# Attention side work reordered in the mixing stage and the second block, and part of it given to GpSimd

### Which function is being tuned?

```python
proj = rms_norm(x, mix_norm_g[l]) @ w_mix_in[l]           # twice: layers 0 and 1
p_rwkv = proj[..., :RWKV_PROJ]
q_m, k_m, v_m = jnp.split(proj[..., RWKV_PROJ:], 3, axis=-1)
y_moba = moba_attention(q_m, k_m, v_m, rel_bias)
...
x = rms_norm(x, final_norm_g)                             # end of the first block
h = rmsnorm(x, norm1_w[l]) * (1.0 + scale1) + shift1      # second block
proj = h @ w_in[l]
(q_m, k_m, v_m, o_m, i_pre, f_pre, q_d, k_d, v_d, g_m, g_d) = jnp.split(proj, split_idx, axis=-1)
qk = jax.nn.silu(causal_conv(jnp.concatenate([q_m, k_m], axis=-1), conv_w[l], conv_b[l]))
...
hm = mlstm_chunkwise(qh, kh, vh, log_i, log_f).astype(x.dtype)
...
qd = partial_rope(rmsnorm(qd, q_norm_w[l]), positions)
kd = partial_rope(rmsnorm(kd, k_norm_w[l]), positions)
hd = diff_attention(qd, kd, vd, lam)
```

### What does the change do?

In the mixing stage chunk banks 3 and up change places; value products of a pair are issued in the middle of the next chunk, except for the last pair; the square roots of the norm stand ahead of the weight rounding, and one weight subtraction stands behind two drains. In the second block GpSimd gets the convolutions of query blocks 2 and 3, the sums of decay row and mask, and the products of rope with the cosine; rope pairs come one per chunk in chunks 11 to 14, with alternating banks; several VectorE steps move ahead of the weight subtraction; and the two square roots of the first norms are taken at once, with `eps` put into the second one's weights.

```diff
         def chunk_bank(c):
-            return ps[:, c if c < 3 else c % 2, :].rearrange("p (m n) -> p m n", m=2)
+            return ps[:, c if c < 3 else (c + 1) % 2, :].rearrange("p (m n) -> p m n", m=2)
...
                 if c >= 3:
-                    sig, k = chunk_taken(0 if c == 4 else c - 2)
+                    sig, k = chunk_taken(c - 3 if c < 5 else c - 2)
...
                     if m and 0 <= c - FIRST_TICK - 2 < MAPS:
+                        if c - FIRST_TICK - 2 in (2, 4, 6):
+                            do_values((c - FIRST_TICK - 4) // 2)
                         do_transposes(c - FIRST_TICK - 2)
...
-                if 0 <= i - 2 and i % 2:
-                    do_values((i - 2) // 2)
+                if c == n - 1:
+                    do_values(MAPS // 2 - 1)
...
-                if c + ways < n:
+                if c + ways < n and c != 1:
                     weights.subtract(dve, c + ways)
...
                     drain(0)
                     drain(1)
+                    weights.subtract(dve, c + ways)
                     mix(0)
...
+                if c == 1:
+                    act.wait_ge(summed.sem, summed.at(1))
+                    A(r_tok[:, :], ps[:, TURN, S:S + TT], ACT.Sqrt, bias=core.param("eps"), scale=1.0 / D)
+                    A(rs[:, :], ps[:, TURN, 0:S], ACT.Sqrt, bias=core.param("eps"), scale=1.0 / D).then_inc(rooted.sem, 1)
                 if c + ways < n:
                     weights.round(act, c + ways)
...
-                if 0 <= i - 2:
-                    take_values(i - 2)
+                if 0 <= i - 3:
+                    take_values(i - 3)
+                if c == n - 1:
+                    take_values(MAPS - 1)
...
         @block.gpsimd
         def _(pool):
+            tt = nc.gpsimd.tensor_tensor
+
+            def cosines(p):
+                pool.wait_ge(partner.sem, partner.at(p + 1))
+                if p == 0:
+                    pool.wait_ge(turning.sem, turning.at(1))
+                for block_i in pairs_of[p]:
+                    ins = tt(qkd[:, block_i, :], qkd[:, block_i, :], cos[:, :], ALU.mult)
+                ins.then_inc(turned_by_cos.sem, 1)
+
+            def convolve_queries():
+                w = core.param("conv_w_2")
+                tap = lambda j: w[:, 8 * j + 2:8 * j + 4].unsqueeze(2).to_broadcast([P, 2, S])
+                src, acc, term = qkm[:, 2:4, :], h[:, 4:6, :], h[:, 6:8, :]
+                tt(acc, src[:, :, 0:S], tap(0), ALU.mult).then_inc(pool_step.sem, 1)
+                for j in range(1, 4):
+                    tt(term, src[:, :, j:j + S], tap(j), ALU.mult).then_inc(pool_step.sem, 1)
+                    pool.wait_ge(pool_step.sem, pool_step.at(2 * j))
+                    if j < 3:
+                        tt(acc, acc, term, ALU.add).then_inc(pool_step.sem, 1)
+                        pool.wait_ge(pool_step.sem, pool_step.at(2 * j + 1))
+                    else:
+                        tt(src[:, :, 0:S], acc, term, ALU.add).then_inc(pool_convolved.sem, 1)
+
             pool.wait_ge(modulated.sem, modulated.at(1))
             nc.gpsimd.dma_start(b.route[:, :], route).then_inc(b.route_loaded.sem, 16)
+            pool.wait_ge(qk_summed.sem, qk_summed.at(1))
+            pool.wait_ge(by_vector.sem, by_vector.at(4))
+            convolve_queries()
+            pool.wait_ge(a_taken.sem, a_taken.at(1))
+            for i in range(M_MAPS):
+                if i >= 2:
+                    pool.wait_ge(turned.sem, turned.at(i - 1))
+                for qt, at, keys in map_tiles(i):
+                    ins = tt(probs[:, i % 2, at:at + keys], a_all[:, i, 0:keys], core.const("causal")[:, S - keys:S], ALU.add)
+                ins.then_inc(m_fronted.sem, 1)
+                if i == 1:
+                    cosines(0)
+                    cosines(1)
+            cosines(2)
+            cosines(3)
...
+                    if m == 1 and c == HEAD_SPREAD:
+                        pe.wait_ge(fronted.sem, fronted.at(MAPS - M_MAPS))
+                        head_spreads(0)
...
                 elif c == 10:
                     pe.wait_ge(qk_normed.sem, qk_normed.at(4))
                     turn_pair(0)
+                    turn_pair(1)
                 elif c == 12:
                     pe.wait_ge(roped.sem, roped.at(1))
-                    turn_pair(1)
-                elif c == 14:
+                    turn_pair(2)
+                elif c == 13:
                     pe.wait_ge(roped.sem, roped.at(2))
-                    turn_pair(2)
+                    turn_pair(3)
...
                 drain(c)
-                if c == BR_M - 1:
+                if c == 7:
+                    dve.wait_ge(gate_spread.sem, gate_spread.at(1))
+                    for j in range(2):
+                        ins = nc.vector.tensor_copy(a_all[:, 2 * j:2 * j + 2, :].rearrange("p h t -> p (h t)"),
+                                                    ps[:, SCORE + j, :])
+                    ins.then_inc(a_taken.sem, 1)
+                    dve.wait_ge(a_taken.sem, a_taken.at(1))
+                elif 11 <= c < 15:
+                    rope_pair(c - 11)
+                elif c == 20:
+                    norm_m()
+                elif c == BR_M - 1:
                     split_y(0)
+                if M_MAPS <= i < MAPS:
+                    front(i)
                 weights.subtract(dve, c + ways)
...
             nc.scalar.activation(ts[:, 0, :], ps[:, TURN:TURN + 2, 0], ACT.Sqrt, bias=core.param("eps"),
+                                 scale=1.0 / D)
+            act.wait_ge(weighted.sem, weighted.at(3))
+            nc.scalar.activation(ts[:, 1, :], ps[:, TURN:TURN + 2, 1], ACT.Sqrt, bias=ts[:, 3, 0:1],
                                  scale=1.0 / D).then_inc(rooted.sem, 1)
-            act.wait_ge(second_mean.sem, second_mean.at(1))
-            nc.scalar.activation(ts[:, 1, :], ts[:, 2, :], ACT.Sqrt, bias=core.param("eps"), scale=1.0 / D).then_inc(rooted.sem, 1)
```

More of the change, by code:

```diff
@@ L1139, in _ @@
                     exponent(i)
-                if 0 <= i - 2:
-                    take_values(i - 2)
+                if 0 <= i - 3:
+                    take_values(i - 3)
+                if c == n - 1:
+                    take_values(MAPS - 1)
                 if c == 1:
-                    act.wait_ge(summed.sem, summed.at(1))
-                    A(r_tok[:, :], ps[:, TURN, S:S + TT], ACT.Sqrt, bias=core.param("eps"), scale=1.0 / D)
-                    A(rs[:, :], ps[:, TURN, 0:S], ACT.Sqrt, bias=core.param("eps"), scale=1.0 / D).then_inc(rooted.sem, 1)
                     keep_share(0)
@@ L2636, in second_stage @@
     SCORE, TURN, VALUE, E0, E1 = 2, 4, 5, 6, 7
-    GATE_SPREAD = 7
+    GATE_SPREAD, HEAD_SPREAD = 7, 20
     pairs_of = [(0, 4), (1, 5), (2, 6), (3, 7)]
@@ L2641, in second_stage @@
     squared = core.sig("squared", 4)
-    weighted = core.sig("square_weights_ready", 2)
+    weighted = core.sig("square_weights_ready", 3)
     summed = core.sig("squares_summed", 1)
-    rooted = core.sig("mean_square_rooted", 2)
-    second_mean = core.sig("second_mean_square_ready", 1)
+    rooted = core.sig("mean_square_rooted", 1)
     on_diagonal = core.sig("token_scales_on_diagonal", 2)
@@ L2659, in second_stage @@
     turning = core.sig("rope_tables_ready", 1)
+    pool_step = core.sig("gpsimd_conv_step", 6)
     by_vector = core.sig("product_taken_by_vector", 6)
@@ L2669, in second_stage @@
     roped = core.sig("rope_done", 4)
-    convolved = core.sig("conv_done", KB)
+    convolved = core.sig("conv_done_by_vector", 6)
+    pool_convolved = core.sig("conv_done_by_gpsimd", 1)
+    turned_by_cos = core.sig("rope_cosine_done", 4)
+    m_fronted = core.sig("decay_exponents_ready", M_MAPS)
     conv_ready = core.sig("conv_ready", KB)
     scored = core.sig("scores_ready", 8)
-    fronted = core.sig("exponents_ready", MAPS)
+    fronted = core.sig("exponents_ready", MAPS - M_MAPS)
     exped = core.sig("exp_ready", MAPS)
@@ L2822, in branch_unit @@
                 elif u == 2:
-                    pe.wait_ge(fronted.sem, fronted.at(MAPS))
+                    pe.wait_ge(fronted.sem, fronted.at(MAPS - M_MAPS))
                 elif u >= 4:
@@ L2874, in score_pair @@
                 if pair:
-                    pe.wait_ge(fronted.sem, fronted.at(M_MAPS + 2 * pair))
+                    pe.wait_ge(fronted.sem, fronted.at(2 * pair))
                 else:
@@ L2934, in turn_pair @@
                 for i, block_i in enumerate(pairs_of[p]):
-                    ins = nc.tensor.matmul(ps[:, E0, i * S:(i + 1) * S], core.const("rope_turn"), qkd[:, block_i, :],
+                    ins = nc.tensor.matmul(ps[:, E0 + p % 2, i * S:(i + 1) * S], core.const("rope_turn"), qkd[:, block_i, :],
                                            start=True, stop=True)
                 ins.then_inc(partner.sem, 1)
-            pe.wait_ge(weighted.sem, weighted.at(2))
+            pe.wait_ge(weighted.sem, weighted.at(3))
             for k in range(KB):
@@ L2965, in _ @@
```

(62 more changed lines are left out.)

### What does the profiler show before the change?

One profiled execution on the slowest core, in us unless ns is written; L12 is line 12 of the kernel. 1 busy time (PEld: TensorE's weight loads), 2 busy tenths in 40 slices (PEclk: granted clock), 3 DMA queues, 4 the chain that ended last, 5 costly groups with the idle time before them and its releaser, 6 DMA issues. The chain is left out here.

```text
span 1962.4 us, 34058 instructions
## 1 busy us (share of the span) xinstructions
PE 1883.7 (96%) x14004; PEld 1651.9 (84%) x14004; DVE 1384.7 (71%) x1962; ACT 1089.9 (56%) x1634; POOL 81.6 (4%) x93
## 2 busy tenths in 40 slices
PE   7999998999999999999889999998998999999999
PEld 5888887999888888889779998887897988888887
DVE  5675785676666566667756665666877769999997
ACT  5444583554544544457545554445645557777875
POOL 1000006000000000000140000000000000000000
PEclk9999999999999999999999999998999989999999
DMA  9755330443665557544206456753433438999994
GB/s 386 284 226 184 148 129 25 152 163 138 244 246 208 199 218 257 207 140 180 76 24 217 151 185 233 257 180 128 152 110 128 151 113 340 366 370 378 376 373 192
DMA packets 56645, 403.91 MB, mean 206 GB/s; under 512 B 6376, under 2 KB 6560, under 8 KB 8240
## 3 DMA queue, kind: packets, MB, share of 16 engines
q1 hardware_dynamic: 51504, 370.63, 51.3%
q0 software_dynamic: 4992, 31.15, 4.1%
HBM read 400.70 MB, written 1.06 MB: 205 GB/s over the span
## 5 line engine op out<-in xcount | busy, mean ns | idle before, releaser
L306 DVE TENSOR_TENSOR weights_split<-ring,weights_split 128x1024 fp32r<-128x1024 f32 x696 | 819.6, 1221 | 197.5 <-ACT weights_split L296 193.5
L296 ACT CAST weights_split<-ring 128x1024 fp32r<-128x1024 f32 x696 | 693.5, 1048 | 207.5 <-PE ps L329 192.2
L327 PE MATMUL ps<-weights_split,act 128*128 128x512 f32 (+1 forms) x896 | 334.6, 373 | 15.2 <-DVE weights_split L306 12.6
L329 PE MATMUL ps<-weights_split,act 128*128 128x512 f32 (+1 forms) x896 | 329.4, 368 | 0.0
L328 PE MATMUL ps<-weights_split,act 128*128 128x512 f32 (+1 forms) x896 | 328.9, 367 | 0.0
L327 PEld LDWEIGHTS ps<-weights_split,act 128*128 128x128 f32 x896 | 169.0, 189 | 43.7 <-DVE weights_split L306 12.6
L329 PEld LDWEIGHTS ps<-weights_split,act 128*128 128x128 f32 x896 | 168.9, 188 | 28.5
L328 PEld LDWEIGHTS ps<-weights_split,act 128*128 128x128 f32 x896 | 169.2, 189 | 26.3
L327 PE MATMUL ps<-act,weights_split 128*128 128x256 f32 x608 | 176.3, 290 | 0.3
L328 PE MATMUL ps<-act,weights_split 128*128 128x256 f32 x608 | 171.4, 282 | 0.0
L329 PE MATMUL ps<-act,weights_split 128*128 128x256 f32 x608 | 171.2, 282 | 0.0
(11 more groups left out here) (539 smaller groups left out, 3298.7 us busy)
## 6 DMA issues: line engine op xcount, KB each, us to landing
ring<-stream SPq DMA_DIRECT2D x348, 1024.0 KB, 4.9
stretch<-ada_in POOLq DMA_DIRECT2D x24, 1024.0 KB, 5.7
y<-c_in POOLq DMA_DIRECT2D x4, 512.0 KB, 5.7
act_room<-mem_in SPq DMA_DIRECT2D x2, 1024.0 KB, 4.8
consts<-w_consts SPq DMA_DIRECT2D x1, 1280.0 KB, 11.9
x<-x_in SPq DMA_DIRECT2D x1, 1024.0 KB, 4.8
stretch<-mem_in POOLq DMA_DIRECT2D x1, 1024.0 KB, 9.6
bias_t<-bias_scratch POOLq DMA_DIRECT2D x1, 1024.0 KB, 11.1
```

Of the source, the lines that this page charges most:

```text
L296: core.nc.scalar.copy(self.hi[:, self.place(i), part], core.slot(chunk)[:, part]).then_inc(self.rounded.sem, 1)
L306: core.nc.vector.tensor_tensor(self.lo[:, self.place(i), part], core.slot(chunk)[:, part], self.hi[:, self.place(i), part].bitcast(F32), A ...
L327: nc.tensor.matmul(out, lhs[0], rhs[0], start=start, stop=False, **kw)
L329: return nc.tensor.matmul(out, lhs[1], rhs[0], start=False, stop=stop, **kw)
```

### How fast was the old version?

| what | value |
|---|---|
| time, median of 3 runs | 1966.77 us (1963.7 to 1966.84) |
| the profiled execution's own time | 1964.17 us |
| its span in the profile | 1962.4 us |
| TensorE matmul busy | 1883.7 us (96%) |
| VectorE busy | 1384.7 us (71%) |
| ScalarE busy | 1089.9 us (56%) |
| GpSimd busy | 81.6 us (4%) |
| mean granted TensorE clock | 0.99 |

### What was predicted before the run?

TensorE was taken to set the end where the change acts, so only its waits counted: 5.9 + 2 + 2.9 + 4 + 1.2 = 16 us, turning 1966.8 into 1951 us, range 1942 to 1961.

### What happened to the run time?

Change in run time: -1.4%.

The changed kernel takes 1938.46 us (median of 4 runs, 1935.04 to 1940.38), the kernel before 1965.24 us in the same comparison: 26.8 us less, a ratio of 0.9861 with a 95% interval of 0.9845 to 0.9877. The forecast was 1951 us, range 1942 to 1961. The profiled execution took 1935.04 us, its span is 1933.3 us.

A forecast was written before the change was run, and what follows sets the result against it.

The forecast's parts named there:

- 6.9 us forecast: Second block's projection: 4 us of rope waits and 2.9 us of the gate-sum wait were to go.
- 4 of the 5.5 us of waits for rope: Second block: scores wait 5.5 us for rope results; 4 us of that was to go.
- the 2.9 us for the gate sums: Second block: scores' 2.9 us wait for the gate-sum copy should go, the copy no longer standing behind two convolutions.
- The reason given for rope's gain: Second block: rope pairs spread over earlier chunks and GpSimd taking half their products were to save 4 us.
- 5.9 us of waits of the value products: Mixing stages: four of six waits for a transposed map, 8.9 us in all, taken as gone.
- 2 us for the bank: Mixing stages: chunk waiting 2.5 us for its bank needs only the first drain, square roots come earlier; about 2 us.
- Ahead of the second block: Before the second block: a square root and small operations leave the chain ending in a 2.5 us wait; 1.2 us saved.
- GpSimd's prices: GpSimd: 1.36 us for 512 elements, 0.63 us for 256; about 9.5 us for the convolutions' seven steps.
- The stall that the prediction feared: Second block: third map's decay row late behind four GpSimd cosines, ScalarE stalls, TensorE waits for weights; 1972 us, slower 0.06.

### Why was the prediction right in its direction and wrong in its size?

The main cause of the measured 26.8 us is the new order of the engines' instructions, VectorE's and TensorE's above all; that GpSimd takes work has no measurable part in it. With all of GpSimd's new work put back on VectorE in the new order the kernel took 1938.57 us, against 1938.46 us. With the mixing stage of before put back alone it took 1949.62 us, so that stage is worth 11.2 us (give or take some 5) and the rest of the change about 15.6. In the profiles the input projection of the second block is 12.7 us shorter, the wait ahead of it 1.0 us; 3.3 us more lie behind it, where the clock differs and idle time hardly does. These are not shown to come from the change: across all kernels run that stretch took 426.8 to 430.1 us, and the kernel with GpSimd's work back on VectorE in the new order took 429.0.

**The second block's waits were mis-sized: 6.9 us forecast, 13.2 us measured.** The prediction took 4 of the 5.5 us of waits for rope and the 2.9 us for the gate sums. The idle time of TensorE in the input projection fell from 15.1 to 1.9 us. The failed step was to price two waits one by one and to put the others of the same stretch at nothing: for a moved map (2.1 us), for map weights (1.5 and 1.2 us) and for the split heads (1.5 us). The waits for rope and for the moved map came from one place: VectorE's subtraction of the next weights, which it reaches early and which makes it sit until ScalarE has rounded them. Whatever stands behind it starts late, and a tail of 6.2 us ended 1.7 us after TensorE's products. With the kernel before changed only so that the first step of each map stands ahead of the subtraction, both kinds of waits were gone, idle time fell from 15.1 to 6.2 us, and the kernel took 1953.38 us instead of 1965.6. The wait for the gate sums stayed at 2.9 us there, and those for map weights and split heads fell by 1.1 us in all; they went only with the other moves of the change, which were not tried one by one.

**The reason given for rope's gain does not hold.** The prediction credited the earlier rope pairs and GpSimd's share of their products. Neither is needed: with rope put back behind the subtraction alone, the kernel took 1939.87 us and no wait for rope came back, and in the kernel before, with rope late and all of it on VectorE, moving the maps' first step alone removed all 5.5 us. Whether earlier rope pairs alone would have done as much was not tried. With VectorE's order of before in the second block and GpSimd keeping its work the kernel took 1948.04 us, with 2.4 us of waits for rope instead of 5.5: there GpSimd's work helps rope, in the new order it makes no measurable difference.

**The mixing stage's idle time was well sized by luck, its clock was left out.** Forecast were 5.9 us of waits of the value products, four of their six waits, and 2 us for the bank; idle time fell from 12.2 to 4.1 us, so 8.1. Two errors cancelled: all six waits belonged to the pairs that were moved, and the value products lost 8.3 of 8.9 us, but new waits of 2.6 us for the key sums came in. Put at nothing in the sum was that the same matmuls took 5.3 us less, as the granted clock rose from 0.98 and 0.96 to 1.00: in the kernel before it fell to its lower level, 1.2 instead of 2.4 GHz, behind the 2.7 us gap of each layer (0.50 from 950 to 956 us). About 2 us came back as a longer wait just behind the stages. 8.1 + 5.3 - 2.1 = 11.3 us by the profiles, where the run with the old stage says 11.2; that they agree so closely is chance, given the interval. What stays open is how much of the clock's part a kernel keeps: with the gaps of the old stage mostly filled by products of constants the clock stayed up in the mixing stages and they were 4.1 us shorter, but the whole took 1966.04 us as before, and its second block ran at a lower clock.

**Ahead of the second block** the wait fell by 1.0 us (2.5 to 1.5); 1.2 were forecast.

**GpSimd's prices were half right.** 9.5 us were forecast for the convolutions, 10.0 measured; the cosines took 1.37 us each instead of 0.63. The stall that the prediction feared came only in part: ScalarE did wait for the third map's decay row, which stood behind four cosines on GpSimd, for 5.95 us, but TensorE did not wait for it. In the projection one wait of TensorE is left, 1.6 us for the gate rows; it was not there before. ScalarE's wait (start, duration, instruction; in brackets the wait and its releaser):

```profile
1433.91 0.81 ACT L3386 ACTIVATE probs<-probs,row_stats 128x128 f32<-128x128 f32 x2 [5.95 <-POOL probs L2825]
```

### What carries over to other kernels?

Where an engine's stream holds an instruction that must wait for the end of the current chunk, everything written behind it inherits that wait; put the side work that others need ahead of it, and count the length of what remains behind it against the time of one chunk. Price such waits as one chain, by the idle time of the stretch, and not row by row. Moving work to an idle engine comes second: here the new order took away 13.2 us of idle time with it and 12.2 us without it.

### What did the runs show of the hardware?

GpSimd and VectorE slowed each other. A cosine product of 256 elements on GpSimd took 1.7 to 1.8 us beside a weight subtraction on VectorE and 0.73 us at the least, and two weight subtractions beside such products took 3.18 us where two take 2.36:

```profile
1428.00 4.77 POOL L2798 TENSOR_TENSOR diff_qk<-diff_qk,rope_cos 128x256 f32<-128x256 f32 x4 [16.01 <-PE ps L2986]
1428.30 3.18 DVE L306 TENSOR_TENSOR weights_split<-ring,weights_split 128x1024 fp32r<-128x1024 f32 x2
```

With no work on GpSimd there the longest subtraction of the 14 in the 60 us around this place took 1.225 us; with it, 1.772 us. The Trainium skill, "SBUF — State Buffer", section "Who interferes with whom", says that a VectorE instruction with two SBUF inputs contends with a GpSimd instruction that reads SBUF; the subtraction reads two tiles in SBUF, and this trace agrees (1.772 against 1.225 us). The largest case here: with GpSimd's convolutions beside them, two convolutions on VectorE took 8.8 us instead of 3.8.

The granted clock did not follow the length of a gap alone. Before the change it fell behind gaps of 2.7 us in the mixing stages (0.91 from 280 to 300 us, 0.83 from 940 to 960) and behind the 2.9 us wait for the gate sums (0.83 from 1420 to 1440), and it stayed at 1.00 from 1500 to 1520 us, around two gaps of 2.1 us. In the changed kernel the projection's idle time is 1.9 us and yet its mean clock is 0.96; it fell right behind the one wait that is left there, 1.65 us for the gate rows (length; busy time and count of TensorE; granted clock; DMA share; GB/s):

```profile
1395.00:1400.00 5.00, 5.00 (x16) 0.50 0.55 180
1400.00:1405.00 5.00, 5.00 (x26) 0.53 0.08 33
1405.00:1410.00 5.00, 5.00 (x44) 1.00 0.00 0
```

At these clocks some 5 of those 10 us were lost, an estimate from the two rows (5 x 0.50 + 5 x 0.47 = 4.9 us), about three times the wait itself. Three other kernels with this wait show such a fall behind it (0.50 to 0.59 over 10 us); the one with VectorE's order of before has the wait too and stayed at 1.00 there. Single profiles of kernels with nearly the same idle time in the projection, 1.8 to 2.9 us, show mean clocks of 0.94 to 0.96.
